# Order of the work at the joins of a float32 transformer kernel: first block of five projections, end of the convolution, gated delta output

### What does this kernel compute?

```python
def mixer_sublayer(h, w_in, conv_dw_w, ..., w_conv_out, ..., w_ssm_out, w_out):
    proj = h @ w_in
    ...
    # the convolution's end: layer norm, silu, projection
    y_conv = silu(layer_norm(conv, conv_ln_w, conv_ln_b)) @ w_conv_out
    ...
    y = y.reshape(b, L, D_INNER) * jax.nn.silu(z)
    yg = yg * lax.rsqrt(jnp.mean(yg * yg, axis=-1, keepdims=True) + NORM_EPS)
    y_ssm = y @ w_ssm_out
    merged = sigmoid(g_conv) * y_conv + sigmoid(g_ssm) * y_ssm
    return merged @ w_out

def _mixer_gdn(h, w_in, conv_w, a_log, dt_bias, norm_g, w_out):
    ...
    o = (o_f + o_b).transpose(0, 2, 1, 3)                   # 8 heads of 128
    o = _rmsnorm(o, norm_g) * jax.nn.silu(z.reshape(bn, s, A_HEADS, A_DV))
    return jnp.matmul(o.reshape(bn, s, A_VW), w_out)
```

### What was edited?

In sections that are not in `NORM_OF`, `pe_first` now waits for the split weights and free accumulators of both halves, and then goes k tile by k tile through both halves. For `a_out` and `b_out` it takes the first four k tiles whole, high and low parts of the activation, and then the last four. At the convolution's end ScalarE does the second half's weight split and the first two SiLU tiles ahead of the last gate copy, and the third of the squares after the SiLU tiles; VectorE does `y_out(15)` ahead of the low parts. In the gated delta part the first block of `a_out` is split by ScalarE once `s2_p` has reached 4, ahead of the last four heads' outputs, and by VectorE ahead of `head_fin` of the last four heads.

```diff
@@ def pe_first
             hi_part, lo_part = ready
+            both = s.name not in NORM_OF
             for h in range(2):
                 pe.wait_ge(hi_ready, 2 * b + s.t0 + h + 1)
                 pe.wait_ge(raw_used, 2 * (b + s.w0) + h + 1)
...
-                slot, q = (s.t0 + 2 * u + h) % 4, out_slot(s, u, h)
+                if both and h == 0:
+                    continue
+                if s.name in ("a_out", "b_out"):
+                    for g4 in range(2):
+                        for i in range(4 * g4, 4 * g4 + 4):
+                            hi_part(i)
+                            for h_ in range(2):
+                                slot, q = (s.t0 + 2 * u + h_) % 4, out_slot(s, u, h_)
+                                pe.matmul(acc[:, q, 0:T], whi[:, slot, i], rhs(i)[0], start=i == 0, stop=False)
+                                pe.matmul(acc[:, q, 0:T], wlo[:, slot, i], rhs(i)[0], start=False, stop=False)
+                        for h_ in range(2):
+                            slot, q = (s.t0 + 2 * u + h_) % 4, out_slot(s, u, h_)
+                            for i in range(4 * g4, 4 * g4 + 4):
+                                if h_ == 0:
+                                    lo_part(i)
+                                m = pe.matmul(acc[:, q, 0:T], whi[:, slot, i], rhs(i)[1], start=False, stop=i == KT - 1)
+                            if g4:
+                                m.then_inc(w_used, 1)
+                    return
+                halves = (0, 1) if both else (h,)
                 for i in range(KT):
-                    if h == 0:
+                    if both or h == 0:
                         hi_part(i)
-                    hh, hl = rhs(i)
-                    pe.matmul(acc[:, q, 0:T], whi[:, slot, i], hh, start=i == 0, stop=False)
-                    pe.matmul(acc[:, q, 0:T], wlo[:, slot, i], hh, start=False, stop=False)
+                    for h_ in halves:
+                        slot, q = (s.t0 + 2 * u + h_) % 4, out_slot(s, u, h_)
+                        pe.matmul(acc[:, q, 0:T], whi[:, slot, i], rhs(i)[0], start=i == 0, stop=False)
+                        pe.matmul(acc[:, q, 0:T], wlo[:, slot, i], rhs(i)[0], start=False, stop=False)
@@ ScalarE, the gate section and the convolution's end
+            def conv_silu(k):
+                act.wait_ge(n_t, 8 * NORM["conv"][0] + k + 1)
+                act.activation(CT[:, k], CT[:, k], ACT.Silu, bias=pc("conv_ln_b", k)).then_inc(u_s, 1)
+                if k:
+                    act.wait_ge(u_s, k)
+                    act.activation(UH[:, k - 1], CT[:, k - 1], ACT.Copy).then_inc(u_hi, 1)
...
                 split_hi(act, SEC["g"] if b < 8 else SEC["conv_out"], b % 8, b % 4, q % 2)
+                if q == 15:
+                    conv_silu(0)
+                    conv_silu(1)
                 gate_raw(q)
...
-                elif q in (6, 10, 14):
+                elif q in (6, 10):
                     y_square((q - 6) // 4)
...
                 if q == 14:
-                    for k in range(DT):
-                        act.wait_ge(n_t, 8 * NORM["conv"][0] + k + 1)
-                        act.activation(CT[:, k], CT[:, k], ACT.Silu, bias=pc("conv_ln_b", k)).then_inc(u_s, 1)
-                        if k:
-                            act.wait_ge(u_s, k)
-                            act.activation(UH[:, k - 1], CT[:, k - 1], ACT.Copy).then_inc(u_hi, 1)
+                    act.preload_act_table_set("silu_and_others")
+                elif q == 15:
+                    for k in range(2, DT):
+                        conv_silu(k)
                     act.wait_ge(u_s, DT)
                     act.activation(UH[:, DT - 1], CT[:, DT - 1], ACT.Copy).then_inc(u_hi, 1)
+                    y_square(2)
@@ ScalarE, gated delta heads
+                else:
+                    act.wait_ge(s2_p, 4)
+                    for h in range(2):
+                        split_hi(act, SEC["a_out"], 0, 0, h)
                 for u in range(2):
                     head_out(2 * g + u, u)
                 for u in range(2):
                     head_scale(2 * g + u, u)
-            for h in range(2):
-                split_hi(act, SEC["a_out"], 0, 0, h)
@@ VectorE, the convolution's end
                     for h in range(2):
                         split_lo(v, SEC["conv_out"], 0, 0, h)
+                    y_out(15)
                     for k in range(DT):
                         v.wait_ge(u_hi, k + 1)
                         v.tensor_tensor(UL[:, k], CT[:, k], UH[:, k].bitcast(F32), ALU.subtract).then_inc(u_lo, 1)
-            y_out(15)
@@ VectorE, gated delta heads
-            for l in range(2, 4):
-                head_fin(l)
             v.wait_ge(raw_used, 2 * SEC["a_out"].w0)
             for h in range(2):
                 split_lo(v, SEC["a_out"], 0, 0, h)
+            for l in range(2, 4):
+                head_fin(l)
```

### What did one profiled run look like?

How to read it: one execution, slowest core, us unless ns; L and a number is a source line. 1 busy time by engine, 2 the same in 40 slices (tenths; PEclk the granted TensorE clock), 3 DMA queues, 4 the chain that set the end, 5 groups by cost and what they waited for, 6 DMA issues and landing times.

```text
span 1500.2 us, 27324 instructions
## 1 busy us (share of the span) xinstructions
PE 1402.9 (94%) x11007; PEld 1363.9 (91%) x11007; DVE 997.9 (67%) x1781; ACT 776.2 (52%) x1220; POOL 385.0 (26%) x336
## 2 busy tenths in 40 slices
PE   4999999988989999999988888999999997999997
PEld 4999999978989999999988878999998997999997
DVE  5787967746767765578665558975466566977442
ACT  3544465675355443556673446664355744756333
POOL 1056674312601000037472410760006000300000
PEclk9899999999999999989999999999999999999999
DMA  9954553323856654645410005465554411465540
GB/s 354 373 184 149 169 157 97 100 98 113 267 183 227 205 183 146 205 132 156 126 57 1 1 1 155 157 195 178 188 169 122 134 57 60 150 193 190 169 140 29
DMA packets 202486, 223.83 MB, mean 149 GB/s; under 512 B 7608, under 2 KB 197723, under 8 KB 200317
## 3 DMA queue, kind: packets, MB, share of 16 engines
q1 hardware_dynamic: 201072, 220.67, 45.9%
q10 hardware_dynamic: 1293, 1.47, 0.3%
HBM read 221.07 MB, written 1.05 MB: 148 GB/s over the span
## 4 chain that ended last, share of the span: by engine, by line
PE 83%; ACT 6%; DVE 6%; issue 2%; DMA 1%; POOL 1%; SPq 0%; ACTq 0%; DVEq 0%; POOLq 0%
PE acc L608 20%; PE acc L609 19%; PE acc L610 19%; PE acc L554 2%; PE acc L555 2%; PE acc L706 1%; PE acc L561 1%; ACT whi L481 1%; DMA XIN<-in_x 1%; DVE wlo L491 1%; PE acc L713 1%; PE acc L2732 1%; PE pm L2871 1%; PE pm L2475 1%; PE acc L2728 1%
## 5 line engine op out<-in xcount | busy, mean ns | idle before, releaser
L481 ACT ACTIVATE whi<-raw 128x1024 fp32r<-128x1024 f32 (+2 forms) x380 | 380.7, 1031 | 227.7 <-PE acc L610 196.6
L608 PE MATMUL acc<-HH,whi 128*128 128x256 f32 x1664 | 477.0, 287 | 8.4 <-issue 5.0
L609 PE MATMUL acc<-HL,whi 128*128 128x256 f32 x1664 | 472.6, 284 | 0.0
L610 PE MATMUL acc<-HH,wlo 128*128 128x256 f32 x1664 | 471.9, 284 | 0.0
L491 DVE TENSOR_TENSOR wlo<-raw,whi 128x1024 fp32r<-128x1024 f32 (+2 forms) x288 | 336.2, 1197 | 166.5 <-ACT whi L481 164.7
L491 POOL TENSOR_TENSOR wlo<-raw,whi 128x1024 fp32r<-128x1024 f32 x92 | 224.5, 2459 | 786.0 <-ACT whi L481 691.7
L608 PEld LDWEIGHTS acc<-HH,whi 128*128 128x128 f32 x1664 | 317.6, 191 | 13.7 <-issue 10.0
L609 PEld LDWEIGHTS acc<-HL,whi 128*128 128x128 f32 x1664 | 317.6, 191 | 0.3 <-issue 0.2
L610 PEld LDWEIGHTS acc<-HH,wlo 128*128 128x128 f32 x1664 | 317.5, 191 | 0.0
L608 PE MATMUL acc<-HIDH,whi 128*128 128x256 f32 x688 | 196.0, 285 | 5.6 <-ACT whi L481 2.2
L610 PE MATMUL acc<-HIDH,wlo 128*128 128x256 f32 x688 | 195.4, 284 | 0.0
(11 more groups left out here) (564 smaller groups left out, 2558.4 us busy)
## 6 DMA issues: line engine op xcount, KB each, us to landing
raw<-in_mlp_w SPq DMA_DIRECT2D x64, 1024.0 KB, 5.3
raw<-in_w_in SPq DMA_DIRECT2D x36, 1024.0 KB, 5.3
raw<-in_w_ffn_in SPq DMA_DIRECT2D x22, 1024.0 KB, 5.3
raw<-in_a_w_in SPq DMA_DIRECT2D x16, 1024.0 KB, 5.9
raw<-in_b_w_in SPq DMA_DIRECT2D x12, 1024.0 KB, 5.3
raw<-in_w_ada_mix SPq DMA_DIRECT2D x8, 1024.0 KB, 5.6
ADR<-in_w_ada_ffn SPq DMA_DIRECT2D x8, 1024.0 KB, 11.4
raw<-in_w_ssm_out SPq DMA_DIRECT2D x8, 1024.0 KB, 5.8
```

The source lines that it names most:

```text
L481: act.activation(whi[:, (s.t0 + 2 * u + h) % 4, 0:k], raw[:, place(s, b, u) % 4, 0:k, h * P:h * P + P], ACT.Copy).then_inc(hi_ready, 1)
L608: pe.matmul(acc[:, q, 0:T], whi[:, slot, i], hh, start=first and i == 0, stop=False)
L609: pe.matmul(acc[:, q, 0:T], whi[:, slot, i], hl, start=False, stop=False)
L610: m = pe.matmul(acc[:, q, 0:T], wlo[:, slot, i], hh, start=False, stop=final and i == k - 1)
```

### What were the times without the change?

| what | before |
|---|---|
| time, median of 3 (lowest to highest) | 1498.42 us (1493.28 to 1500.12) |
| profiled execution: its own time / its span | 1501.94 us / 1500.2 us |
| PE busy | 1402.9 us, 94% |
| PEld busy | 1363.9 us, 91% |
| DVE busy | 997.9 us, 67% |
| ACT busy | 776.2 us, 52% |
| POOL busy | 385.0 us, 26% |
| chain that ended last, by engine | PE 83%, ACT 6%, DVE 6%, issue 2% |
| mean granted TensorE clock | 0.97 of full speed |

### Faster or slower?

About level: a run takes 0.35% less time than it did.

| what | before | after |
|---|---|---|
| time, median of 20 (lowest to highest) | 1499.48 us (1492.97 to 1502.98) | 1494.42 us (1490.68 to 1497.48) |
| ratio to before, 95% interval | | 0.9965 (0.9955 to 0.9975) |
| profiled execution: its own time / its span | 1501.94 / 1500.2 us | 1491.8 / 1490.1 us |

The change gains 5.2 us by the ratio (3.7 to 6.7 us), about half of the 10.0 us forecast. The two profiled executions stand 10.1 us apart.

What follows compares the result with a forecast made beforehand. TensorE was taken to bound the kernel almost everywhere, so its idle time at the joins counts. The terms 5.2 + 4.0 + 5.4 - 3.4 - 1.2 sum to 10.0 us gained, about 1488.5 us, range 1482 to 1497 us.

Steps and rivals of the forecast that it cites:

- the gated delta join: Start of `a_out` after the delta head sums: weights split early let TensorE start when the sums end, 5.2 us gained.
- GLA's output block: `b_out`: half the work fits into the 2.54 us wait and the slower clock behind is shorter, 4 us gained, an estimate.
- The convolution's end: TensorE's 5.43 us wait for the gate copy goes, but the sums then wait for the last square: 5.4 us gained.
- The new wait in `conv_b`: First block of `conv_b`: TensorE must wait for the second half's low split on VectorE, 3.4 us lost.
- The new wait in `w_out`: Start of `w_out`: TensorE waits for one more split, charged as one low split, 1.2 us lost.
- all other stages only shift: Everywhere outside the five changed places: stages move in time only, with no gain or loss.
- The rival named in the prediction: Convolution and delta gains go back to transfer waits and lower clock, both new waits stay: 1503 us; no separate chance given.

### Why the gain was half of the forecast

The change made the kernel 5.2 us faster (3.7 to 6.7). The main cause of this outcome is that two new waits took back much of what three joins gained. With the first projection's convolution block (`conv_b`) and `w_out` of the first mixer left in the old order, and everything else changed, the kernel took 1485.50 us, ratio 0.9912 (0.9891 to 0.9933), a gain of 13.2 us. With them in the new order it took 1494.42 us, ratio 0.9965. The new order makes TensorE wait for both halves' split weights before its first product. In `conv_b` VectorE makes the second half's low split only after its eight norm steps, and TensorE stood 5.53 us in place of 1.74.

The forecast was 1488.5 us, a gain of 10.0 us, in five terms. What failed is the size of three of them, read here from the two traces: the gated delta join gave 4.0 us and not 5.2, GLA's output block 2.9 and not 4.0, and the wait in `conv_b` cost 4.3 us and not 3.4. These three make up all of the 3.2 us by which the stretches fall short.

- The convolution's end, forecast at 5.4 us because the sums behind it must wait for the last square: right. (The two times that the prediction names, 333.8 and 328.3 us, are 5.5 us apart.) The stretch is 5.6 us shorter, TensorE waits 0.96 us for that square, and the change made there alone gave a ratio of 0.9954, or 6.9 us (4.5 to 9.4).
- The new wait in `conv_b`, forecast at 3.4 us: right in mechanism. The block takes 4.3 us longer in the trace of the whole change, 3.8 us of it idle time and 0.6 us slower matmuls (mean granted clock 0.64 against 0.72 of full speed). With this order alone in the kernel before, the block took 3.2 us longer and the time rose by 3.9 us (ratio 1.0026, 1.0013 to 1.0039), which does not exclude 3.4.
- The new wait in `w_out`, forecast at 1.2 us: 1.3 us in the trace. It was not run alone. In the old order the stretch took 11.2 us in three traces and 12.1 to 12.2 us in four, where TensorE was at 1.2 GHz for 6.8 instead of 3.4 us. The 12.50 us after goes with 3.4 us, so the 1.3 us are not clock but the longer wait ahead of the first product (4.89 against 3.61 us).
- The gated delta join, forecast at 5.2 us, the whole idle time: this step failed. The idle time went and the block became 6.6 us shorter, more than forecast, but a gain at the block does not all reach the end. VectorE's chain to the next norm's sums ended only 5.5 us earlier, so TensorE's wait there rose from 1.1 to 2.1 us; a low clock behind the block cost 1.5 us more in two of three traces. So 4.0 us are kept in the changed kernel. With the delta part alone the kernel was 2.3 us faster (0.1 to 4.2), and 5.2 us lie outside that.
- GLA's output block (`b_out`), forecast at 4.0 us by an estimate of the slower clock: too large, for the same reason. The block is 3.4 us shorter (1.9 us less waiting for the last high parts, the rest less time at the low clock), TensorE's wait for VectorE's chain rose from 1.0 to 1.7 us, and 2.9 us reach the next MLP. The change made there alone measured 1.6 us (from 4.0 us faster to 0.6 us slower), which does not tell it from nothing.

The times share out the miss in another way. Without the two waits the change gained 13.2 us (9.9 to 16.3) of the 14.6 us forecast for the three joins. By the difference of the two ratios the waits cost 7.9 us, uncertain by about 3.5 us, in place of the 4.6 us charged. The intervals are too wide to choose between this and the stretches.

The statement that all other stages only shift held for the work but not for its time. Summed, the five changed stretches give 6.8 us in the traces, and the time says 5.2 us (3.7 to 6.7). The 1.6 us between them are not settled. The unchanged stretches of the same two traces differ by 3.3 us, more than what is missing. TensorE was at 1.2 GHz for 57.5 us of them before and 45.2 us after, and the stretch ahead of `conv_b`'s block took anything from 34.1 to 36.7 us in the eight traces of the two kernels and the six variants.

The clock is the open part of the account. Each execution has its mean granted clock on record. The mean is 0.972 in the 50 executions of the kernel before that the variants were timed against and 0.974 in the 20 of the changed one, but 0.978 without the two waits and 0.977 with the convolution's end alone, so part of what these two gained is clock. With the delta part alone it is 0.972, as before, though its one trace had 6.8 us less at 1.2 GHz in the changed stretch. By 0.46 us for each such us (below) that is 3.1 us of the 5.5 us which the trace shows, and the 2.4 us left are close to the 2.3 us measured. This is an estimate and not a test: it says that idle time saved shows in the time, and that clock regained at one join need not.

The idea that whatever TensorE gains or loses at a join is largely given back behind it is refuted as a whole, because leaving out the two waits paid in full. For the two joins with a norm's sums behind them it is right in part, by the waits above.

The rival named in the prediction, gains given back to transfers and clock with 1503 us as its end, did not come about. The costs it kept were real, but at the convolution's end all of the gain stayed.

### What carries over to other kernels?

When one order of work is set for several sections by one flag, price each section by itself: here three of five sections gained 12.5 us in the traces and two lost 5.6 us, and a condition on the name kept the gain (13.2 us in place of 5.2). Interleaving two halves helped where the activations arrived late and the weights were ready, and hurt where the second half's weights were what arrived last. And look at the next join behind the one that is shortened: what reaches the end is the gain less what TensorE then waits longer there for another engine's chain, here 1.0 of 6.6 us behind the delta heads and 0.7 of 3.4 us behind GLA's output block.

### What did the runs show of the hardware?

TensorE's clock makes stretches without any change differ by more than most of the terms above. The stretch between `conv_b`'s first block and the last gate output has the same matmuls in all eight traces. It took 273.93 us in the kernel before and 264.57 us in the kernel with the convolution's end alone:

```profile
45.14:309.71 264.57, 258.98 (x2132) 250.15 (x2130) 207.66 (x443) 140.43 (x239) 135.02 (x56) 0.99 0.53 169
```

By the trace's record of the clock, TensorE was at 1.2 GHz for 23.9 us of the first and 3.4 us of the second, so 20.5 us more at the low level cost 9.4 us, or 0.46 us each. The Trainium skill, "TensorE: Matmul & The Clock Gate", section "HAM oscillation — how this bites in real kernels", puts the penalty at half of the time spent at the low level; the traces agree, with 0.46.

The clock also fell while TensorE was busy without a break. In the kernel before, TensorE began a series of 48 narrow products, of only 32 columns each, at 62.77 us, and 23 of them had started when the clock fell. The windows around that fall:

```profile
60.00:65.20 5.20, 5.20 (x48) 5.20 (x46) 4.42 (x4) 2.61 (x4) 0.00 (x0) 1.00 1.10 362
65.20:75.40 10.20, 10.20 (x49) 10.20 (x49) 3.86 (x3) 1.67 (x4) 0.00 (x0) 0.50 1.06 373
75.40:80.00 4.60, 4.60 (x41) 4.60 (x41) 1.44 (x6) 2.25 (x3) 0.00 (x0) 1.00 1.03 370
```

and one of the narrow products just ahead of it, from PE's timeline:

```profile
64.92 0.26 PE L2496 MATMUL pm<-WSH,HL 128*128 128x32 f32 x1
```

The 1.2 GHz level lasted 10.2 us here, 6.8 us in the trace of the kernel after and 3.4 us in the trace of the whole change without the two waits, at the same narrow products. Why it differs from execution to execution was not tried.
